# Router logits with the router's columns as TensorE weights, in two halves that one more product adds

## What was changed

The router's 64 columns become the weights and the 128 tokens stream. The eight products of k go alternately to two halves of the output's partitions: k = 0 to 3 accumulate in partitions 0 to 63, k = 4 to 7 in partitions 64 to 127. ScalarE copies this 128x128 result to SBUF (`halves_out`), and one more float32 product, with the copied halves as weights and two stacked identities streamed, adds the halves and turns them back to tokens by experts (`sum_halves`). The sum of tile t - 3 is issued inside `mix(t)`, behind k = 1; the last three stand behind the logits of tile 7 and inside the first two units of the shared expert.

```diff
+            both_halves = room(NE)
+            halves = [room(P), little(P)]
...
                     def mix(t):
...
+                            if k == 1 and t >= 3:
+                                sum_halves(t - 3)
                         last.then_inc(mixed, 1)
...
                         pe.wait_ge(wr_loaded, 16)
                         if t >= 2:
                             pe.wait_ge(sig, t - 1)
-                        for k in range(KT):
-                            last = pe.matmul(pl[t % 2][:R, 0:NE], h2T[:, k, t * P:t * P + R], wr[:, k, :],
-                                             start=(k == 0), stop=(k == KT - 1))
-                        last.then_inc(lg, 1)
+                        for k in range(KT // 2):
+                            for a in range(2):
+                                j = a * (KT // 2) + k
+                                last = pe.matmul(pl[t % 2][a * NE:(a + 1) * NE, P:P + R], wr[:, j, :], h2T[:, j, t * P:t * P + R],
+                                                 start=(k == 0), stop=(k == KT // 2 - 1))
+                        last.then_inc(lg_halves, 1)
+
+                    def sum_halves(t):
+
+                        R = rows_of(t)
+                        pe.wait_ge(sum_ready, 1)
+                        pe.wait_ge(lg_out, t + 1)
+                        pe.matmul(pl[t % 2][:R, 0:NE], halves[t % 2][:, 0:R], both_halves, start=True, stop=True).then_inc(lg, 1)
...
                     def unit(q):
...
+                                if half == 0 and k == 1 and q < 2:
+                                    sum_halves(NT - 2 + q)
...
                     logits(NT - 2)
+                    sum_halves(NT - 3)
                     unit(0)
...
+                    def halves_out(t):
+                        R = rows_of(t)
+                        act.wait_ge(lg_halves, t + 1)
+                        act.copy(halves[t % 2][:, 0:R], pl[t % 2][:, P:P + R]).then_inc(lg_out, 1)
+
                     def sigmoid(t):
                         R = rows_of(t)
+                        halves_out(t)
                         act.wait_ge(lg, t + 1)
                         act.activation(score[:R, t, :], pl[t % 2][:R, 0:NE], ACT.Sigmoid).then_inc(sig, 1)
...
+                    dve.tensor_tensor(both_halves, con[:, C_ID:C_ID + NE], con[:, C_ID + NE:C_ID + P], ALU.add).then_inc(sum_ready, 1)
```

More of the change, by code:

```diff
@@ L1236, in mix_and_route @@
         sh_down_loaded = S("sh_w_down")
+        lg_halves, lg_out, sum_ready = map(S, ("mx_logit_halves", "mx_logit_halves_out", "mx_sum_of_halves"))
         sh_loaded, sh_prod, sh_sig, sh_gated, sh_done = map(S, ("sh_w", "sh_prod", "sh_sig", "sh_gated", "sh_done"))
```

## The program it belongs to

```python
x = x + g1 * mix                               # mix = merged @ w_mix_out
h = rms_norm(x) * (1 + sc2) + sh2
hf = h.reshape(b * t, d)
...
scores = jax.nn.sigmoid(jnp.matmul(h, w_router, preferred_element_type=jnp.float32))   # (n, 64)
biased = scores + router_bias.astype(jnp.float32)
... # group-limited top-k on biased, weights from scores
```

## Baseline

| | |
|---|---|
| time before, median of 3 runs | 2289.0 us (2284.86 to 2289.72) |
| the profiled execution: time, span | 2286.66 us, 2284.9 us |
| TensorE (PE) busy | 2173.7 us, 95% of the span |
| PE weight loads (PEld) busy | 1854.8 us, 81% |
| VectorE (DVE), ScalarE (ACT) busy | 1231.5 us (54%), 994.0 us (44%) |
| granted TensorE clock, mean | 0.976 of full speed |
| the logits' instructions (L1426) | x144, 1074.5 to 1176.8 us |

### Its profile

One profiled execution on the slowest core, in us unless ns is written; L12 is line 12 of the kernel. 1 busy time (PEld: TensorE's weight loads), 2 busy tenths in 40 slices (PEclk: granted clock), 3 DMA queues, 4 the chain that ended last, 5 costly groups with the idle time before them and its releaser, 6 DMA issues. The chain is left out here.

```text
span 2284.9 us, 41685 instructions
## 1 busy us (share of the span) xinstructions
PE 2173.7 (95%) x11758; PEld 1854.8 (81%) x11759; DVE 1231.5 (54%) x2127; ACT 994.0 (44%) x1787; POOL 470.3 (21%) x532
## 2 busy tenths in 40 slices
PE   5999899999999989998988999999999999999888
PEld 2767668999999989997866888888887877888763
DVE  4633673111322331216767656577777767777766
ACT  3312894121111021113421556577676666667652
POOL 1300000000000000000001243445444443444430
PEclk8999899999999999999999999999999999999999
DMA  7360201112111101125321888899889989898976
GB/s 289 135 225 6 96 1 47 46 37 74 46 38 46 37 19 46 46 74 216 114 73 66 283 243 280 236 295 302 283 287 292 313 285 290 275 292 300 309 211 215
DMA packets 147262, 386.56 MB, mean 169 GB/s; under 512 B 21421, under 2 KB 85749, under 8 KB 122629
## 3 DMA queue, kind: packets, MB, share of 16 engines
q1 hardware_dynamic: 117220, 307.02, 37.2%
q0 software_dynamic: 29808, 78.05, 14.7%
q10 hardware_dynamic: 176, 0.75, 0.1%
HBM read 349.34 MB, written 70.07 MB: 184 GB/s over the span
## 5 line engine op out<-in xcount | busy, mean ns | idle before, releaser
L2113 DVE TENSOR_TENSOR ex_wgu_lo<-ex_stage_gu,ex_wgu_hi (+1 forms) x256 | 296.5, 1220 | 59.9 <-ACT ex_wgu_hi L2039 59.9
L1962 PE MATMUL ex_pgu<-ex_wgu_hi,ex_xT_hi 128*128 (+1 forms) x784 | 315.3, 402 | 5.6 <-DVE ex_xT_lo L2125 4.7
L1895 POOL COPY ex_index_gather<-place_x 128x1 int32 (+1 forms) x101 | 103.4, 1024 | 1013.8 <-issue 1013.8
L1962 PE MATMUL ex_pgu<-ex_wgu_hi,ex_xT_lo 128*128 (+1 forms) x784 | 308.3, 393 | 0.0
L1962 PE MATMUL ex_pgu<-ex_wgu_lo,ex_xT_hi 128*128 (+1 forms) x784 | 307.4, 392 | 0.0
L2039 ACT CAST ex_wgu_hi<-ex_stage_gu (+1 forms) x256 | 249.5, 1047 | 58.6 <-DMA ex_stage_gu<-in_w_exp_up 32.5
L1884 POOL DMA_INDIRECT sum_rows<-ex_y,ex_index_scatter x98 | 173.4, 1770 | 409.5 <-issue 287.6
L969 PE MATMUL cv_ph<-fourth_r,cv_split 128*128 128x352 f32 (+1 forms) x1152 | 222.8, 328 | 2.1 <-DVE cv_split L1015 2.1
L969 PEld LDWEIGHTS cv_ph<-fourth_r,cv_split 128*128 128x128 f32 x1152 | 196.9, 189 | 2.2 <-DVE cv_split L1015 2.2
L1962 PEld LDWEIGHTS ex_pgu<-ex_wgu_hi,ex_xT_hi 128*128 128x128 f32 x784 | 148.7, 190 | 36.9 <-issue 7.3
L1981 PE MATMUL ex_py<-ex_wdn_hi,ex_hT_hi 128*128 x392 | 165.0, 421 | 13.2 <-DVE ex_hT_lo L2138 13.2
(11 more groups left out here) (333 smaller groups left out, 4077.6 us busy)
## 6 DMA issues: line engine op xcount, KB each, us to landing
ex_stage_gu<-in_w_exp_gate SPq DMA_DIRECT2D x64, 1024.0 KB, 7.5
ex_stage_gu<-in_w_exp_up SPq DMA_DIRECT2D x64, 1024.0 KB, 10.7
ex_stage_dn<-in_w_exp_down SPq DMA_DIRECT2D x64, 1024.0 KB, 7.6
front_room<-in_w_ada SPq DMA_DIRECT2D x26, 512.0 KB, 5.5
w_ahead<-in_w_in SPq DMA_DIRECT2D x24, 512.0 KB, 3.9
third<-in_w_ada SPq DMA_DIRECT2D x16, 512.0 KB, 8.4
early_late<-in_w_in SPq DMA_DIRECT2D x16, 512.0 KB, 3.9
front_room<-in_w_in SPq DMA_DIRECT2D x3, 2048.0 KB, 12.4
```

The costliest lines, as they stand in the source:

```text
L1962: last = pe.matmul(pgu[:, :], xT[a][:, k, :], w, start=(k == 0 and (a, c) == PASSES[0]), stop=(k == KT - 1 and (a, c) == PASSES[-1]))
L2113: dve.tensor_tensor(gu_piece(1, slot, q), gu_raw(slot, q), gu_piece(0, slot, q).bitcast(F32), ALU.subtract).then_inc(gu_lo, 1)
```

## Measured

Slower: a run takes 0.82% more time than it did.

The changed kernel took 2306.4 us (median of four runs, 2296.6 to 2307.8) where the kernel before took 2286.9 us (median of four; the three known at the forecast gave 2289.0): 19.4 us more, a ratio of 1.0082, 95% interval 1.006 to 1.0104. The time lies 2.4 us above the forecast of 2304 us and inside its range.

What follows compares the result with a forecast made beforehand. The prediction took TensorE as the bound in the loop over token tiles; stalls before the sums add 4 x 2.8 + 2 x 1.9 = 15 us to 2289.0 us, the tail about cancels, giving 2304 us, range 2298 to 2317.

Steps and rivals of the forecast that it cites:

- its sum: Loop over token tiles: time lost to TensorE's stalls at six mixes, 4 x 2.8 + 2 x 1.9 = 15 us.
- about cancel: In the tail behind the loop, shorter logits and two short sums were to offset each other, about no net change.
- The side on which no wait occurs: Token loop: ScalarE's copy precedes the sum, nine tiles save about 0.6 us each, 2284 us; faster was given 0.05.

## Looking back

### Why the prediction was right, and what it weighed wrongly

- **The main cause, forecast and shown.** The change made the kernel slower by 0.8% (2306.4 us against 2286.9 us) because its extra product, which adds the two halves of the logits, is issued a quarter of the way into the next tile's mix, while ScalarE makes the copy that it reads only behind the eviction of the transposes. TensorE stood idle 1.6 to 2.7 us at each of six tiles, 13.8 us in all. With nothing but the copy moved to the front of ScalarE's round the kernel took 2284.5 us beside 2282.2 us of the kernel before; with nothing but the sum moved from k = 1 to k = 4 it took 2280.3 us. With either edit the loop over the tiles is 1.7 us shorter than in the kernel before, and the whole cannot be told from it.
- **The place of the wait.** The prediction counted, in the trace before the change, from a tile's transposes to the end of ScalarE's eviction, and put the sum 7.85 us behind the transposes. The eviction ended 7.44 us behind them before and after the change, and the sum began after 7.75 us.
- **The size of the wait as time.** The prediction put a tile at 16.4 us instead of 13.6 us and the loop's loss at 15 us. Where the clock held, such a tile took 16.26 us (from 1103.35 to 1119.61 us in a second trace of the change), and with the wait filled by other products, so that only the delay is left, the loop lost 13.4 us. The first tile lost 1.5 us, the last 1.7 us, the one before it 2.2 us.
- **The clock: mechanism named, chance too low.** The prediction gave one in four to a loss of some 2 us at each wait because the clock falls behind it, and left this out of its sum. The clock fell behind five of the six waits in one trace of the change and behind three in another, at 1.5 to 1.6 us each and once 3.0 us: 9.3 and 4.7 us. With products put into the wait it stayed at 1.00 behind all six, and the loop took 94.9 us instead of 104.3 and 99.7 us. In the whole time this share is not shown: the ratios of 1.0059 with the wait filled and 1.0082 for the change have intervals that overlap. The row before the change that could have counted for more is the idle of 3.74 us behind the loop, after which the granted clock was 0.50. The Trainium skill, "TensorE: Matmul & The Clock Gate", section "HAM oscillation — how this bites in real kernels", describes a loop whose every tile starts at half clock since TensorE waits between tiles. The traces agree in part: the clock was 0.50 behind a wait of 2.70 us, but it fell behind five and behind three of six waits, not behind each.
- **Luck in the number.** The forecast of 2304 us came within 2.4 us, but the loss did not: 19.4 us where 15 us were forecast, and 2.1 us of that miss are hidden because the kernel before came to 2286.9 us and not to the 2289.0 us that the forecast started from. The stage lost more than forecast, 18.1 and 22.8 us in the loop of the two traces, since the clock's share came on top of a delay of 13.4 us where 15 us were counted; the tail moved by -1.4 and +0.6 us, so that "about cancel" holds there. In the single traces the experts' stretch, 12 to 13 us shorter than in the kernel before, hid more than half of this: the spans are 2294.8 and 2288.2 us against 2284.9 us. Whether that is chance stays open.
- **The gain that could not arrive.** The logits did become shorter: sixteen instructions of 128 streamed columns took 0.85 us, where the prediction left open between 1.0 us, if the two column halves overlap, and 1.9 us. The Trainium skill, "TensorEngine Tiling (Array Packing)", section "Performance Considerations", names this very exchange of the operands with two column tiles for a streamed size of 64. That section gives no time for it; here it is 0.85 us against 1.87 us. The side on which no wait occurs was forecast to save about 0.6 us a tile, 2284 us. With the wait taken away a tile saves 0.27 us (13.59 to 13.32 us): 0.56 us from the first weight load of the transposes to that of the mix (2.78 to 2.22 us), of which the sum takes back 0.29 us. The forecast had 0.9 us there, without the two gaps of 0.17 us around the logits. Over the whole kernel that is no difference that can be measured (ratios 1.0007 and 0.9989, both intervals holding 1).

### What to carry to other kernels

A product that reads another engine's output belongs behind the point in time at which that engine's queue reaches the copy, and this is read from the profile before the change: find the last instruction ahead of the copy in that engine's order, and count from there. A wait of TensorE costs more than its length when the granted clock behind it falls, so look at the clock of the windows behind each wait. And when two kernels differ by about 1%, compare fixed points on both sides of the changed stage, since a stretch behind it can hide half of the loss in a single trace.

### What the runs showed of the hardware

- Waits of the same length did not always cost the same: behind 2.72 and 2.70 us of idle the clock was 0.65 and 1.00 in the next 4 us of one execution, and behind a wait of 1.83 us it fell in both traces of the change, while behind one of 1.55 us it stayed at 1.00 in both.
- The new logits, whose products have 64 weight columns and write to the two halves of the partitions in turn, have a gap of 0.17 us on both sides, with "issue" as its cause; the sum, with 128 weight columns inside the mix, has none. Weights of 64 columns alone do not make the gap. The mix of the last tile has them too (L1407 below, 128*64): the gap still stands between the logits and it, and none stands between it and the next transposes.

```profile
1163.97 0.85 PEld L1433 LDWEIGHTS mx_pl<-mT,w_ahead 128*64 128x64 f32 x16 [0.17 <-issue]
1164.99 0.19 PEld L1407 LDWEIGHTS mx_pm<-third_r,mix_split 128*64 128x64 f32 x2 [0.17 <-issue]
...
1179.23 0.36 PEld L1407 LDWEIGHTS mx_pm<-third_r,mix_split 128*64 128x64 f32 x2
1179.70 1.03 PEld L1420 LDWEIGHTS mx_pt<-con,mx_h2b 128*128 128x128 f32 x8
```

- The Trainium skill, "TensorEngine Tiling (Array Packing)", section "Tiling Modes", says that changing the tiling mode drains the engine. That would account for the gaps; no run here took the mode change away alone.
